# Splitting the weights: the high parts move from GpSimd to ScalarE

## The diff under test

ScalarE makes the high parts of tiles 3 to 131, in two halves, in a new function high(n) that waits for the loaded row and the free slot. It is called at the start of tile n-2, ahead of what ScalarE does in that tile; for tiles 3 and 4 it stands between the first squares. GpSimd's split(n) makes the low part only; it waits for each half by the new semaphore w_his. SyncE, TensorE and VectorE keep their programs.

```diff
             def split(n):
                 slot, raw = n % WS, w_raw[n % RAW]
-                pool.wait_ge(w_loaded[n % RAW], (n // RAW + 1) * 16)
                 if n >= WS:
                     pool.wait_ge(proj_done, last_unit(SEQ[n - WS]))
-                for part in halves:
-                    done = step(pool.tensor_scalar(w_hi[slot][:, part], raw[:, part], 1.0, 1.0, ALU.mult, ALU.mult))
-                need(done)
-                for part in quarters:
+                for i, part in enumerate(quarters):
+                    if i % 2 == 0:
+                        pool.wait_ge(w_his, 2 * (n - 3) + 1 + i // 2)
                     last = pool.tensor_tensor(w_lo[slot][:, part], raw[:, part], w_hi[slot][:, part].bitcast(F32),
                                               ALU.subtract)
                 last.then_inc(w_split, 1)
...
+            def high(n):
+                act.wait_ge(w_loaded[n % RAW], (n // RAW + 1) * 16)
+                if n >= WS:
+                    act.wait_ge(proj_done, last_unit(SEQ[n - WS]))
+                for part in (slice(0, D // 2), slice(D // 2, D)):
+                    copy(w_hi[n % WS][:, part], w_raw[n % RAW][:, part]).then_inc(w_his, 1)
...
             for b in range(5):
                 first_square(b, P if b < 4 else NS)
+                if b == 1:
+                    high(3)
                 if b == 2:
                     diag_of("a", 0, 2)
             keep(0)
             diag_of("b", 256, 2, True)
+            high(4)
             first_square(5)
...
                         per = 4 // len(chunks(q)) if name not in MEM_TILES else 4
+                        if part == 0 and (q or name not in FIRST):
+                            high(POS[q, name] + 2)
                         if part % per == per - 1 and (q or name not in FIRST):
                             evac(q, name, part // per)
...
                 for half in range(2):
                     for o in range(4):
+                        n = POS[q, f"O{half}{KPS[o]}"] + 2
+                        if n < len(SEQ):
+                            high(n)
                         if q + 1 < NQ and (half, o) in ((0, 1), (0, 2), (0, 3), (1, 0)):
                             for k in range(2 * (4 * half + o - 1), 2 * (4 * half + o)):
                                 h_hi_of(q + 1, 0, k)
```

More of the change, by code:

```diff
@@ L367, in layer @@
         ones_set, first_his, act_his = sems("ones_set first_his act_his")
+        w_his = sem("w_his")
         w0_loaded, w_pieces, k_split, kept, gated = sems("w0_loaded w_pieces k_split kept gated")
@@ L600, in _ @@
             step, need = chain(pool, pool_step)
-            halves = [slice(a, a + D // 2) for a in range(0, D, D // 2)]
             quarters = [slice(a, a + D // 4) for a in range(0, D, D // 4)]
```

## What the kernel has to compute

```
h  = rms_norm(x, pre_g)
z  = h @ w_in                        # 1024 x 3072: B, C, h, z of the convolution; q, k, v, gate; mem q, mem gate
y_conv = B * conv3(C * h_c) * silu(z_c)
y_swa  = window attention(q, k, v; 128 back, ALiBi, sinks) * silu(z_a)
y_mem  = attention(q_m over 256 memory tokens) * silu(z_m)       # memory keys and values: rms_norm(mem) @ w_mk, w_mv
y  = concat(y_conv, y_swa, y_mem) @ w_out                        # 1024 x 1024
out = x + rms_norm(y, post_g)
```

## Where the time went without the edit

| | us |
|---|---|
| median of three runs | 855.13 |
| the profiled execution | 854.95 |
| its span | 853.1 |
| TensorE busy | 844.9 |
| GpSimd busy | 599.9 |
| VectorE busy | 468.6 |
| ScalarE busy | 242.8 |

### Profiler output for the unedited kernel

The page is one execution under the profiler, slowest core; times in us unless marked ns, Lnnn a source line. Parts: engine busy times, 40 slices in busy tenths (PEclk is TensorE's granted clock), DMA queues, the critical chain, the costliest instruction groups (busy, mean ns, idle before and its releaser), DMA issues.

```text
span 853.1 us, 13891 instructions
## 1 busy us (share of the span) xinstructions
PE 844.9 (99%) x5306; PEld 706.6 (83%) x5306; DVE 468.6 (55%) x1023; ACT 242.8 (28%) x669; POOL 599.9 (70%) x802
## 2 busy tenths in 40 slices
PE   8999999999999999999999999999999999999997
PEld 8999999998877877787887778777777887787785
DVE  6428777976351556676542436775545054577414
ACT  6424322313110444232211323431121134224111
POOL 6799575666888666866969675667388984766771
PEclk9999999999999999999999999999999999999999
DMA  9764322117456223216556422222633732222232
GB/s 345 277 217 148 125 75 75 54 60 297 124 176 244 99 99 124 75 50 190 195 195 232 140 99 99 75 75 38 229 124 104 250 104 75 77 73 75 70 153 99
DMA packets 39907, 115.87 MB, mean 136 GB/s; under 512 B 6625, under 2 KB 13025, under 8 KB 39425
## 3 DMA queue, kind: packets, MB, share of 16 engines
q1 hardware_dynamic: 39264, 113.93, 40.0%
q10 hardware_dynamic: 576, 1.06, 0.3%
HBM read 105.73 MB, written 10.26 MB: 136 GB/s over the span
## 4 chain that ended last, share of the span: by engine, by line
PE 97%; DVE 1%; DMA 1%; issue 0%; ACT 0%; ACTq 0%; DVEq 0%
PE pj L664 70%; PE pa L664 23%; PE pa L816 2%; PE pa L772 1%; DMA w_raw<-in_weights 1%; DVE c_t L1426 0%; PE pa L690 0%; DVE c_t L1424 0%; DVE o_nat L1626 0%; DVE z_t L1337 0%; DVE g_t L1336 0%; DVEq L245 0%; PE pa L738 0%; ACT w_hi L1022 0%; DVE o_nat L1609 0%
## 5 line engine op out<-in xcount | busy, mean ns | idle before, releaser
L616 POOL TENSOR_TENSOR w_lo<-w_raw,w_hi 128x256 fp32r<-128x256 f32 x516 | 413.3, 831 | 10.8
L664 PE MATMUL pj<-h_hi,w_hi 128*128 128x512 f32 (+2 forms) x936 | 334.1, 357 | 1.3 <-DVE w_lo L1274 0.8
L664 PE MATMUL pj<-h_hi,w_lo 128*128 128x512 f32 (+2 forms) x936 | 328.4, 351 | 0.0
L664 PE MATMUL pj<-h_lo,w_hi 128*128 128x512 f32 (+2 forms) x936 | 328.1, 351 | 0.0
L613 POOL TENSOR_SCALAR w_hi<-w_raw 128x512 fp32r<-128x512 f32 x258 | 170.0, 676 | 196.3 <-PE pj L664 157.0
L664 PEld LDWEIGHTS pj<-h_hi,w_hi 128*128 128x128 f32 x936 | 176.4, 188 | 31.6 <-issue 8.8
L664 PEld LDWEIGHTS pj<-h_hi,w_lo 128*128 128x128 f32 x936 | 176.4, 188 | 23.3
L664 PEld LDWEIGHTS pj<-h_lo,w_hi 128*128 128x128 f32 x936 | 176.5, 189 | 21.5
L664 PE MATMUL pa<-w_hi,y_hi 128*128 128x512 f32 x160 | 62.6, 392 | 0.0
L664 PE MATMUL pa<-w_lo,y_hi 128*128 128x512 f32 x160 | 62.4, 390 | 0.0
L664 PE MATMUL pa<-w_hi,y_lo 128*128 128x512 f32 x160 | 62.2, 389 | 0.0
(11 more groups left out here) (212 smaller groups left out, 1011.7 us busy)
## 6 DMA issues: line engine op xcount, KB each, us to landing
w_raw<-in_weights SPq DMA_DIRECT2D x130, 512.0 KB, 3.6
res<-in_x_prompt SPq DMA_DIRECT2D x16, 512.0 KB, 7.4
out_y_prompt<-o_nat SPq DMA_DIRECT2D x15, 512.0 KB, 5.8
x_row<-in_x_prompt SPq DMA_DIRECT2D x12, 512.0 KB, 3.7
x_t<-in_xt SPq DMA_DIRECT2D x12, 512.0 KB, 6.0
first_rows<-in_x_prompt SPq DMA_DIRECT2D x4, 512.0 KB, 8.5
mkt_s<-in_mkt SPq DMA_DIRECT2D x2, 1024.0 KB, 5.0
memv_c<-in_cache_mv SPq DMA_DIRECT2D x4, 512.0 KB, 7.4
```

Source lines behind the costliest of these rows:

```text
L616: last = pool.tensor_tensor(w_lo[slot][:, part], raw[:, part], w_hi[slot][:, part].bitcast(F32), ALU.subtract)
L664: return pe.matmul(out, lhsT, rhs, start=start, stop=stop)
```

## On the chip

About level: a run takes 0.46% more time than it did.

| | before | after |
|---|---|---|
| median, us (four runs each) | 854.94 | 858.85 |
| lowest and highest | 854.43, 855.51 | 858.12, 861.08 |
| the profiled execution | 854.95 | 861.08 |
| its span | 853.1 | 859.3 |

The ratio is 1.0046, with a 95% interval of 1.0034 to 1.0058: slower by 0.46%, where 0.36% was forecast. Two executions of the runs further on, one of the kernel before at 932.79 us and one of e10 at 1207.0 us, were in a slow state with a low granted clock throughout and are left out of the ratios.

The account below looks back on a forecast made before the run. The prediction took TensorE, busy 844.9 of 853.1 us, as the bound. A stall of 3.1 us plus 0.1 at the start made 3.2, on 854.95 or 855.13, so it said 858.2 us, range 855.9 to 863.0.

Parts of the forecast that it names:

- The term that counts: Output stage of group 2: late weight rows delay ScalarE's squares, so TensorE waits 3.1 us for a bank in O10.
- The third rival: TensorE returns at half clock after the stall in O10 of group 2, giving 861.3 us; chance 0.07.
- the likeliest case: The single stall in O10 of group 2, 858.2 us in all; chance 0.64.
- TensorE waited for none of it after the start, so it is worth nothing: Taking 170 us of busy time off GpSimd gains nothing.
- The bound of 2.4 us: Most that relieving GpSimd could gain, from TensorE's three listed waits, all ahead of the change.
- (a) After the exponentials: Twelve places in groups 1 to 3: Z3 of group 1 has 1.7 us to spare, no cost.
- The second rival: GpSimd's quarters take 1.5 us in the 12 places after the exponentials, costing 6 us, 864 with the stall; chance 0.13.
- (b) The memory tiles: Short memory tiles of group 0: MV1 ready at 55.0, wanted at 55.63; cost 0, other end 0.5 us.
- (c) The start: Tile 3's split delays GpSimd's power for rstd and the diagonals; cost 0.1 us, between 0 and 0.5.
- (d) The other output stages: Groups 0, 1 and 3: ScalarE waits for transfers, squares in group 1 begin 0.8 us late, no cost.
- The first rival: No stall at O10 if O12's row lands by 620.3, giving 855.2 us; chance 0.11.

Follow-up runs that it names:

- e10: Against the kernel after: ScalarE makes the high part of tile 3 ahead of the first squares, not behind the second; 858.57 us, ratio 1.0039.
- e1: Against the kernel after: GpSimd again makes the high parts of tiles 94 to 101, in the output stage of group 2; 854.90 us, ratio 0.9991.
- e2: Against the kernel after: ScalarE makes the high parts of tiles 94 to 101 only, GpSimd all others; 860.65 us, ratio 1.0059.
- e6: Against the kernel after: five more 128x512 copies on ScalarE ahead of the squares of O0 in group 2; 862.31 us, ratio 1.0077.
- e5: Against the kernel after: in group 2 the loads of res and xs_res are issued behind O12's row of weights; 855.82 us, ratio 1.0003.
- e4: Against the kernel after: in group 2 O12's high part is made behind the five squares of O0; 856.59 us, ratio 1.0011.
- e8: The kernel after run again, unchanged; 859.53 us, ratio 1.0043.
- e11: Against the kernel after: the edits of e10 and e1 joined; 854.79 us, ratio 0.9991.
- e12: The edit of e1 against the kernel after, run a second time; 854.77 us, ratio 0.9991.
- e9: Against the kernel after: 12 constant matmuls on TensorE ahead of the wait in O10 of group 2; 858.13 us, ratio 1.0036.
- e3: Against the kernel after: in the output stage of group 2 ScalarE makes h_hi ahead of the high part; 856.87 us, ratio 1.0016.
- e7: Against the kernel after: 24 constant matmuls on TensorE ahead of the wait in O10 of group 2; 860.36 us, ratio 1.0050.

## Review

### Why the prediction was right, step by step

**The term that counts** was right in place, cause and order: the only stage that grew is the output stage of group 2, TensorE waits for the sample bank, ScalarE idles until 616.9 and 623.6 (forecast 616.7 and 623.4), squares from 625.89 (625.9), bank free at 629.3 (629.2), wait 2.9 (3.1). e1 and e2 show that it is the whole loss, e6 that it is paid one for one. That it hangs on the landing of O12's row alone, as the prediction had it, is half of it: e5 shows that this row sets the last 2.1 us of the squares' delay of 6.3, and e4 and e5 that O10's row, through h_hi 2 and 3 and VectorE, would have held them until about 623.6 anyway.

**The third rival came true in part.** I had it at 0.07 as an alternative, with 3.1 us on top. It came in four of the five profiles with a wait of 2.8 us or more in which TensorE stood idle (after, e2, e6, e8) and not in the fifth (e10), at 1.5 to 3.0 us. The reason against it, that the pause before the fall in the earlier trace rows was longer, was worth little: the same trace of after shows the fall 2.3 us into the wait here and more than 3 us after the last matmul at its end.

```profile
853.00:854.00 1.00, 0.57 (x3) 0.14 (x1) 0.97 (x1) 0.39 (x1) 0.00 (x0) 1.00 0.41 164
...
857.00:858.00 1.00, 0.00 (x0) 0.00 (x0) 0.00 (x0) 0.00 (x0) 0.00 (x0) 0.70 1.00 373
```

The page of the Trainium skill that the prediction cited (TensorE: Matmul & The Clock Gate, Part 1) has idleness bring the throttled state back; the trace agrees, with 0.50 behind the wait. It should have been given a larger chance and been added to the likeliest case, not set beside it.

**"TensorE waited for none of it after the start, so it is worth nothing"** is the step that failed, by 0.8 us in the traces. The bound of 2.4 us was taken from the table of waits, which does not list short gaps. Before Q0 of group 1 in the kernel before, GpSimd's low part ended at 246.36, the first matmul came 0.33 behind its forerunner in place of 0.23, and the second (246.81) 0.31 behind the first:

```profile
246.17 0.39 PE L664 MATMUL pj<-h_hi,w_lo 128*128 128x512 f32 x1
246.50 0.47 PE L664 MATMUL pj<-h_hi,w_hi 128*128 128x512 f32 x1
```

and in the kernel after, where the parts are ready earlier:

```profile
246.91 0.39 PE L663 MATMUL pj<-h_hi,w_lo 128*128 128x512 f32 x1
247.14 0.39 PE L663 MATMUL pj<-h_hi,w_hi 128*128 128x512 f32 x1
```

The gaps at Q0 of groups 1 and 2 (0.42 together) and some in the attention step ahead of CB1 of group 0 (0.39), whose cause was not followed, closed. They closed in the traces of all kernels in which ScalarE works outside group 2 and stayed in e2's. The ratios of e1, e11 and e12 agree with a gain of 0.8, but their intervals reach from 1.5 us to none.

So 858.2 was near the median partly by luck, since two errors offset each other: -0.8 for the gaps, and 1.5 to 3.0 in most traces for the clock.

**(a) After the exponentials:** no cost, as said. In group 1 GpSimd begins at 286.42 and needs 0.84 a quarter; Z3 is wanted at 291.84, 2 us later than ready (forecast 1.7). The second rival, quarters of 1.5 us, did not come in any of the twelve places.

```profile
286.42 6.70 POOL L615 TENSOR_TENSOR w_lo<-w_raw,w_hi 128x256 fp32r<-128x256 f32 x8 [8.88 <-ACT w_hi L1021]
```

**(b) The memory tiles:** no cost, 0.6 to spare.

**(c) The start:** forecast 0.1, bounded by 0.5; it was 0 in the first trace of the kernel after and 1.7 in the second. The bound was wrong since it took the landing of the rows as fixed: a late row now delays tile 3's split, and that the power. Besides, some traces show waits of up to 2.4 us for tile 0's parts and others none (e1 has none, e12 0.5, with the same code throughout; after has 2.4, e9 none). That goes with the landing of the second part of tile 0's row, at 6.3 us in the traces of e1 and e9, 7.4 in e12's and 8.2 in that of after, and accounts for the 1.13 there.

**(d) The other output stages:** no cost, though the squares in group 1 came later than worked out (415.33 against 412.98 before, 1.8 of it beyond the shift of the whole kernel, forecast 0.8), since O12's row landed later there than before. The fourth square waits for TensorE again, so it had caught up.

**The first rival, not slower,** needed O12's row by 620.3. It came at 623.6. e5 is nearly that rival made by hand, at 855.8: with the row at 620.93 the prediction's rule leaves a wait of 0.6, and 0.9 was measured. A still earlier row would have helped little, since h_hi 5 waits for VectorE then.

### What to carry to other kernels

When work is moved to an engine that is idle on average, go by the one place where the waits that it brings stand ahead of something that a full engine needs; here 8 of 129 tiles cost everything and the others gave 0.8 us back. Where a forecast stall leaves TensorE without work for about 3 us, add the half clock behind it to the likeliest case as a cost that may double the stall, and don't take the table of waits as the bound of a gain: differences of matmul starts of a tenth of a microsecond sum up. If one place is bad, leave that place as it was before looking for a better order in it: e3 and e4 still lost 1.4 and 0.9 us, e5 was level with the kernel before, and e1 was 1.0 us better than e5 by the ratios.

### What the runs showed of the hardware that I had not expected

- The clock's fall is not a matter of the length of the wait alone: it came about 2.3 us into a wait in the kernel after, 5 us into that of e6, and not at all in 2.9 us in e10. At the start of e6 it came after a wait of only 2.1 us and when TensorE had been back at work from 9.33 on: the clock was 1.00 in 10:11 and 0.50 in 12:14. What decides it these runs leave open.
- The stretch at half clock differed between executions with the same wait behind the same work: 629 to 635 in one, 631 to 634 and 629 to 632 in others.
- Constant matmuls of 128x128, two records each, 0.11 us apart, filled the wait in e7 and e9, and the clock was 1.00 through it in both traces.
